# Key transposes in bursts of two over four PSUM banks; convolution taps and four condition blocks at later places

**Profiler page.** How to read it: one execution, slowest core, us unless ns; L and a number is a source line. 1 busy time by engine, 2 the same in 40 slices (tenths; PEclk the granted TensorE clock), 3 DMA queues, 4 the chain that set the end, 5 groups by cost and what they waited for, 6 DMA issues and landing times.

```text
span 1212.5 us, 28260 instructions
## 1 busy us (share of the span) xinstructions
PE 1177.5 (97%) x11603; PEld 1101.0 (91%) x11603; DVE 687.4 (57%) x1334; ACT 574.5 (47%) x736; POOL 421.1 (35%) x243
## 2 busy tenths in 40 slices
PE   8998999989999999999999999999999999999997
PEld 7998999979988787787789999999999999999997
DVE  3553444535544546633545548589999895683112
ACT  3643333223354444432333237676777775574443
POOL 1174656200000002200000002366677679606773
PEclk9999999999999999999999999999999999999998
DMA  9999999998899878899999998585857445455542
GB/s 320 317 349 296 348 345 365 358 384 304 285 324 312 275 251 290 260 369 337 334 372 354 302 284 290 201 286 164 280 169 251 141 156 184 136 171 162 165 140 95
DMA packets 242658, 325.17 MB, mean 268 GB/s; under 512 B 12436, under 2 KB 162788, under 8 KB 242116
## 3 DMA queue, kind: packets, MB, share of 16 engines
q1 hardware_dynamic: 218412, 284.60, 70.8%
q10 hardware_dynamic: 22470, 32.94, 8.2%
q0 software_dynamic: 1648, 5.82, 1.5%
HBM read 317.96 MB, written 7.06 MB: 268 GB/s over the span
## 4 chain that ended last, share of the span: by engine, by line
PE 79%; DMA 9%; DVE 5%; SPq 4%; issue 2%; ACT 1%; POOL 0%; DVEq 0%; ACTq 0%
PE PS L316 18%; PE PS L320 18%; PE PS L319 18%; DMA XR<-in_ada_w 9%; PE PS L418 5%; PE PS L1032 4%; SPq L396 3%; PE PS L1059 3%; PE PS L1290 2%; PE PS L718 2%; DVE PS L1818 2%; PE PS L719 2%; PE PS L720 2%; SPq L402 1%; PE PS L2022 1%
## 5 line engine op out<-in xcount | busy, mean ns | idle before, releaser
L316 PE MATMUL PS<-HH,WHI 128*128 128x288 f32 x1792 | 546.3, 305 | 7.6 <-issue 3.5
L320 PE MATMUL PS<-HH,WLO 128*128 128x288 f32 x1792 | 529.4, 295 | 0.0
L319 PE MATMUL PS<-HL,WHI 128*128 128x288 f32 x1792 | 529.2, 295 | 0.0
L310 POOL TENSOR_TENSOR WLO<-WRAW,WHI 128x1024 fp32r<-128x1024 f32 x155 | 373.2, 2423 | 335.0 <-ACT WHI L305 334.6
L305 ACT ACTIVATE WHI<-WRAW 128x1024 fp32r<-128x1024 f32 x272 | 284.6, 1055 | 346.8 <-PE PS L320 222.4
L316 PEld LDWEIGHTS PS<-HH,WHI 128*128 128x128 f32 x1792 | 337.8, 189 | 17.2 <-issue 13.7
L319 PEld LDWEIGHTS PS<-HL,WHI 128*128 128x128 f32 x1792 | 338.0, 189 | 0.0
L320 PEld LDWEIGHTS PS<-HH,WLO 128*128 128x128 f32 x1792 | 337.4, 188 | 0.2 <-issue 0.2
L310 DVE TENSOR_TENSOR WLO<-WRAW,WHI 128x1024 fp32r<-128x1024 f32 x117 | 144.6, 1238 | 134.1 <-ACT WHI L305 133.3
L1818 DVE SCALAR_TENSOR_TENSOR PS<-ACTS,CWT,PS 128x288 f32<-128x288 f32 x448 | 192.5, 514 | 4.2 <-ACT PS L1803 3.4
L718 PE MATMUL PS<-HH,WHI 128*128 128x288 f32 x384 | 115.3, 300 | 0.4 <-POOL WLO L310 0.4
(11 more groups left out here) (289 smaller groups left out, 929.6 us busy)
## 6 DMA issues: line engine op xcount, KB each, us to landing
XR<-in_ada_w SPq DMA_DIRECT2D x192, 512.0 KB, 8.9
WRAW<-in_c_w_in SPq DMA_DIRECT2D x96, 512.0 KB, 3.8
XR<-in_cache_b_k SPq DMA_DIRECT2D x128, 256.0 KB, 5.5
XR<-in_cache_b_v SPq DMA_DIRECT2D x128, 256.0 KB, 5.6
WRAW<-in_ab_w_in ACTq DMA_DIRECT2D x62, 512.0 KB, 7.0
WRAW<-in_ab_w_in SPq DMA_DIRECT2D x50, 512.0 KB, 7.7
WRAW<-in_ab_w_out SPq DMA_DIRECT2D x32, 512.0 KB, 9.7
WRAW<-in_c_w_out SPq DMA_DIRECT2D x32, 512.0 KB, 3.5
```

The source lines that it names most:

```text
L310: eng.tensor_tensor(WLO[:, c], WRAW[:, c], WHI[:, c].bitcast(F32), ALU.subtract).then_inc(w_lo[c], 1)
L316: first = pe.matmul(out, whi, HH[:, k, :], start=start, stop=False)
L319: pe.matmul(out, whi, HL[:, k, :], start=False, stop=False)
L320: return pe.matmul(out, wlo, HH[:, k, :], start=False, stop=stop)
```

**Old kernel.**

| | us |
|---|---|
| median of 3 runs | 1215.69 (1213.45 to 1216.23) |
| profiled execution, own time | 1214.23 |
| its span in the trace | 1212.5 |
| TensorE matmul busy in the span | 1177.5 (97%) |
| start and first projections, 0 to 34: TensorE busy | 29.92 |
| projections, 34 to 236: TensorE busy | 195.86 of 202 |
| prompt heads, 236 to 332: TensorE busy | 90.06 of 96 |
| key stage, 332 to 485: TensorE busy | 148.71 of 153 |

**Computes.**

```python
m = jax.nn.silu(c) @ ada_w[layer] + ada_b[layer]          # shift, scale, gate: 3 x 2048 each
h = rmsnorm(x, norm_g) * (1.0 + scale) + shift
u_a, v_a, z_a, q, k, v, z_b = jnp.split(h @ ab_w_in, idx, axis=-1)
# prompt: 8 heads of attention within 256 tokens
# samples: scores of q with 1024 cached keys (8 pages of 128) and the new ones
s = einsum('hqd,hqnkd->hqnk', q * scale, ks) - slopes * dist
# layer 1
glu = a * sigmoid(b); y = conv(concat([prev, glu]), c_conv_w) + c_conv_b   # 31 taps per channel
```

**Modification.** The load of the taps moves from the small loads of the start to behind the load of the second weight chunk, and their transposes and copy move behind projection chunk 12; four of ten warming products in the start are left out. Condition blocks 12 to 15 move from heads 0, 2, 4, 6 to heads 1, 3, 5, 7, and their read-out on DVE to heads 2, 4, 6, 8. In the key stage two groups of transposes are issued in a row, then two products; the groups use M2 and M3 and, for the second burst of a quarter, the accumulator pair that is idle, except in the first quarter of an even unit. Scores of two head pairs are issued together behind the first burst of a quarter.

```diff
@@ small loads, start
-            act.dma_start(CWROW, c_conv_w[0]...).then_inc(s_cw, 16)       # in small_loads
+            act.dma_start(CWROW, c_conv_w[0]...).then_inc(s_cw, 16)       # behind hi_load(act, 1)
-            pe.wait_ge(s_cw, 16)
-            for t in range(4):
-                last = pe.transpose(PS[:, M1, 124 * t:124 * t + 124], CWROW[:, t, :], IDENT[0:124, 0:124])
-            last.then_inc(s_cwt, 1)
             pe.wait_ge(xt_cp, KC)
-            keep_warm(pe, ACC[3], 10)
+            keep_warm(pe, ACC[3], 6)
@@ part_products, qkv_dve
+            if i == 12:
+                (the wait and the four tap transposes)
+                if i == 13:
+                    dve.wait_ge(s_cwt, 1)
+                    dve.tensor_copy(CWT[:], PS[:, M1, 0:KC * CW]...)
@@ prompt_pe, prompt_dve
-                if h in (0, 2, 4, 6):
+                if h in (1, 3, 5, 7):
                     ada_sum(pe, 12 + h // 2, 12 + h // 2, M1)
-                    ada_home(dve, 12 + h // 2, 12 + h // 2, M1)
+                if h in (2, 4, 6, 8):
+                    ada_home(dve, 11 + h // 2, 11 + h // 2, M1)
@@ key stage
+        def k_boundary(u, c):
+            return u % 2 == 0 and c == 0
+        def k_bank(u, c, g4):
+            if g4 < 2 or k_boundary(u, c):
+                return (M2, M3)[g4 % 2]
+            return bank_pair(NPART + 4 + u // 2 + 1)[g4 % 2]
@@ k_turn
-            if g >= 2:
-                pe.wait_ge((kt_a, kt_d)[g % 2], g // 2)
+            burst = g // 2
+            if g4 == 2 and c == 1 and u % 2 == 0:
+                pe.wait_ge(acc_free, NPART + 4 + u // 2)
+            if g4 >= 2 and k_boundary(u, c) or g4 < 2 and c == 1 and u % 2 == 0:
+                pe.wait_ge((kt_a, kt_d)[g % 2], burst)
+            elif burst >= 2:
+                pe.wait_ge((kt_a, kt_d)[g % 2], burst - 1)
@@ k_pe
-                    for g4 in range(4):
+                    for g4 in (0, 2):
                         k_turn(pe, u, c, g4)
+                        k_turn(pe, u, c, g4 + 1)
                         n, g = 16 + 2 * u + c // 2, 4 * (c % 2) + g4
-                        rest_part(pe, n, g, x_used[c] if g4 == 3 else None)
                         if g == 0 and n > 16:
-                            k_scores(pe, (n - 17) // 2, 2 * ((n - 17) % 2) + 1)
-                        if g == 6:
-                            k_scores(pe, u, c - 1)
+                            for x in range(2):
+                                k_scores(pe, (n - 17) // 2, 2 * ((n - 17) % 2) + x)
+                        rest_part(pe, n, g, x_used[c] if g4 == 2 else None)
+                        rest_part(pe, n, g + 1)
...
+            k_scores(pe, 7, 2)
             k_scores(pe, 7, 3)
```

More of the change, by code:

```diff
@@ L498, in start_act @@
             hi_load(act, 1)
+            act.dma_start(CWROW, c_conv_w[0].rearrange("w (k p) -> (w k) p", p=P).rearrange("(t r) p -> r t p", t=4)
+                         ).then_inc(s_cw, 16)
             act.dma_start(PTAB, page_table.rearrange("(a s) t -> a (s t)", a=1)).then_inc(s_ptab, 16)
@@ L518, in small_loads @@
             act.dma_start(VROWS2, ada_b.rearrange("l (k p) -> (l k) p", p=P)).then_inc(s_vec, 16)
-            act.dma_start(CWROW, c_conv_w[0].rearrange("w (k p) -> (w k) p", p=P).rearrange("(t r) p -> r t p", t=4)
-                         ).then_inc(s_cw, 16)
         XSQ = [A(HOFF, D), A(HOFF + D, D), A(HOFF, D, NS * DS)]
@@ L607, in start_dve @@
             link(dve, "dve", dve.tensor_copy(SLROW, PS[:, M2, 288:289]))
-            dve.wait_ge(s_cwt, 1)
-            dve.tensor_copy(CWT[:], PS[:, M1, 0:KC * CW].rearrange("p (w k) -> p k w", k=KC)).then_inc(s_setup_cp, 1)
-            dve.wait_ge(s_setup_cp, 3)
+            dve.wait_ge(s_setup_cp, 2)
             ada_home(dve, 0, 0, M0)
@@ L721, in part_products @@
                 last.then_inc((s_half, w_used)[pair], 1)
+            if i == 12:
+                pe.wait_ge(s_cw, 16)
+                for t in range(4):
+                    last = pe.transpose(PS[:, M1, 124 * t:124 * t + 124], CWROW[:, t, :], IDENT[0:124, 0:124])
+                last.then_inc(s_cwt, 1)
             if i in SUM_AT:
@@ L787, in qkv_dve @@
                     lows(dve, SUM_AT[i - 1])
+                if i == 13:
+                    dve.wait_ge(s_cwt, 1)
+                    dve.tensor_copy(CWT[:], PS[:, M1, 0:KC * CW].rearrange("p (w k) -> p k w", k=KC))
                 if i == 46:
@@ L1031, in k_turn @@
                     at = 512 * (2 * j2 + t) + P * ((2 * hh + h2) % 4)
-                    last = pe.transpose(PS[:, (M2, M3)[g % 2], (2 * h2 + t) * P:(2 * h2 + t + 1) * P],
+                    last = pe.transpose(PS[:, k_bank(u, c, g4), (2 * h2 + t) * P:(2 * h2 + t + 1) * P],
                                         XR[:, c, at:at + P], IDENT[:])
@@ L1042, in k_save @@
             if g % 2 == 0:
-                eng.activation(dst, PS[:, M2, :], ACT.Copy).then_inc(kt_a, 1)
+                eng.activation(dst, PS[:, k_bank(u, c, g4), :], ACT.Copy).then_inc(kt_a, 1)
             else:
-                eng.tensor_copy(dst, PS[:, M3, :]).then_inc(kt_d, 1)
+                eng.tensor_copy(dst, PS[:, k_bank(u, c, g4), :]).then_inc(kt_d, 1)
         def k_scores(pe, u, hh):
```

**Outcome.** The kernel now needs 1.3% less time.

The changed kernel takes 1197.24 us (median of 6 runs, 1195.24 to 1204.52) against 1213.84 us for the kernel before in runs beside it. The ratio is 0.9871, 95% interval 0.9842 to 0.99, so it is faster by 1.3%, some 16 us. The forecast was 1209 us.

A forecast was written before the change was run, and what follows sets the result against it. TensorE, busy 97% of the span, was taken to set the time in all three stages. Start 1, prompt heads 3 and keys 3 us sum to 7 us, so 1208.7 us, forecast as 1209 us; range 1203 to 1215 us.

The forecast's parts named there:

- the key stage, put at 3 us: Key stage: bursts alone give next to nothing, paired score groups 1.5 us, and TensorE's waits for key copies mostly go; net 3 us.
- the start, put at 1 us: Start: four tap transposes and four warming products leave the path to the first projection; up to 1.9 us earlier, 1 us counted.
- 3 us for the prompt heads: Prompt heads: condition blocks one head later find their weights landed; net 3 us gained.
- eight transposes in a row: Key stage: eight end after 1.04 us against 0.60 for four; the second four cost 0.44 us, as between products.
- a pair of score groups: Key stage: pairing the score groups saves perhaps 0.1 us a pair, 1.5 us in all.
- some would return at the even units: Key stage: at the four even-block boundaries the bursts share two banks, and some waits for key copies return.
- 3.6 + 1 - 1: Prompt heads: 3.6 us of weight waits gained, perhaps 1 us of slow restart, about 1 us lost ahead of own scores.
- the block of head 0: Prompt heads: this condition block waits 0.78 and 2.86 us for weights; one head later they have landed, 3.6 us gained.
- the 1 us lost ahead of the own scores: Prompt heads: the last block's read-out on DVE falls behind the last prompt take, ahead of the own scores; about 1 us lost.
- The slow TensorE: Prompt heads: slow restart of TensorE, perhaps 1 us gained besides the 3.6 us of waits.
- The strongest way to the other side: Key stage: buffers freed 9 us later, first key pages late, boundary bursts wait; gives back 7 us and 3 more: 1219 us.

**Why the prediction was right in direction and wrong in size.**

The forecast was 7 us faster and 1209 us; measured were some 16 us and 1197.24 us, below the range of 1203 to 1215 us. The direction and the three places were right. The steps that failed are two terms of the sum: the key stage, put at 3 us, and the start, put at 1 us. The third, 3 us for the prompt heads, lies within the interval of what was measured. The main cause of the outcome is that TensorE, busy for 97% of the span, loses less time in three stages: 6.8 us come from the key stage (interval 3.9 to 9.7), 4.1 us from the condition blocks at the later heads (1.7 to 6.4), 3.4 us from the start (1.2 to 5.7), each measured by a kernel with that part alone.

Keys, forecast 3 us, measured 6.8 us (ratio 0.9944) and 7.6 to 7.9 us of the stage. The forecast said that eight transposes in a row cost what they cost between products; that held (a burst with its two products takes 1.67 us, two separate groups 1.68). It priced a pair of score groups at 0.1 us saved, 1.5 us in all. That was less than half of what it saves. In the kernel before, a score group (L1059) stood between a product and the next transposes:

```profile
383.43 0.60 PE L1032 MATMUL PS<-IDENT,XR 128*128 128x128 f32 x4
...
384.36 1.07 PE L1059 MATMUL PS<-ACTS 128*32 128x256 f32 x16
385.36 0.66 PE L1032 MATMUL PS<-IDENT,XR 128*128 128x128 f32 x4
385.77 0.38 PE L316 MATMUL PS<-HH,WHI 128*128 128x288 f32 x1
```

Such a group cost 1.14 us: the next transposes began 1.09 us later than without it (385.36 - 383.43 = 1.93 us against 0.84), and were 0.05 us slower to hand over. In the changed kernel a burst with a pair behind it takes 3.73 us instead of 1.67, so a pair costs 2.06 us. It saves 2 x 1.14 - 2.06 = 0.22 us, and sixteen save 3.5 us. Another 3.7 us are waits, 4.2 us before and 0.5 us after; the forecast had seen 3.2 us of them and counted on about half, since some would return at the even units. Only one of 0.2 us did. That leaves 0.4 us of the 7.6 us without an account. Pairs alone, with two banks, brought 4.6 us of the stage and left 3.2 us of waits, now of transposes for banks. Bursts over four banks without pairs brought 1.9 us. Only both together bring the 7.6 us.

Heads, forecast 3 us (its own terms, 3.6 + 1 - 1, add up to 3.6), measured 4.1 us in time and 5.2 us of the stage. That the block of head 0 would find its weights one head later was right: its 3.64 us of waits are gone with this part alone, and 1.02 us of them is left in the changed kernel. So was the 1 us lost ahead of the own scores (0.97 us measured). The block before it, which is not moved, waited 1.61 us before, 0.85 us with this part alone and nothing in the changed kernel. In the other kernels its wait lies between 0 and 2.4 us whichever heads are used, so this part is not shown to belong to the change. The slow TensorE was undersized: with this part alone, waits of 5.3 us fell to 0.9 us, 1.0 us was lost, and the stage shrank by 5.2 us, which leaves about 1.8 us to the clock, where 1 us was forecast. The kernel before was granted 0.83 between 266 and 276 us, 1.00 with this part alone; 17% of these 10 us gives an estimate of 1.7 us. Window of before, with the granted clock third from the end:

```profile
266.00:276.00 10.00, 7.14 (x76) 6.38 (x68) 2.78 (x7) 2.43 (x6) 0.00 (x0) 0.83 1.06 385
```

Start, forecast 1 us of at most 1.9, measured 3.4 us with this part alone. At the end of the projections the traces agree: 234.8 to 238.0 us in the four with the old start, 231.9 to 234.3 us in the four without the transposes and fillers, about 4 us apart. The forecast saw only TensorE's work: four transposes and four fillers less, half of it lost again because the stage behind is full of transfers and waits 5.8 us for condition weights. Three things were otherwise.

First, the first projection came forward by 5.1 us, because without the 248 KB of taps the condition quarters landed in time: 2.3 us of waits went, and with them TensorE's slow stretch (granted 0.57 between 24 and 28 us before, 1.00 after). The forecast did not connect the moved load with these waits.

Second, most of this larger lead was lost behind, as the forecast said of its own, but for another reason, so that this was luck. With the tap load put back alone, the first projection started 3.8 us later, the projections ended no later (231.9 against 232.4 us), and the kernel took 1197.38 us against 1197.24. What ate the lead in the changed kernel was not transfers: TensorE's waits for condition weights in the projections were 4.0 us with the load moved and 3.9 us with it put back, but its waits for ACT, DVE and POOL were 3.4 us against 0.35 us. The longest, 2.25 us, was for a bank that ACT emptied late, because the load of the page table, issued directly behind the moved tap load, held ACT for 5.83 us (0.34 us before). So the load's new place is worth nothing that could be measured here; that no place would be is not shown.

Third, the waits for condition weights behind, which the forecast took as a loss, shrank. What stays, about 4 us at the end of the projections, goes with the transposes and fillers left out; which of the two was not separated. In the kernel before, the third condition block waited 3.69 us for its last quarter and TensorE was granted 0.91 in the 20 us around it:

```profile
96.56 1.93 PE L418 MATMUL PS<-XR,CT 128*32 128x128 f32 x32 [3.69 <-DMA XR<-in_ada_w]
```

With the tap load early but the transposes and fillers out, that wait was 1.98 us and the clock 1.00. Over all traces it was 3.3 to 4.1 us with the old start and 0 to 2.9 us without these transposes and fillers. Why a lead of 1.3 us brought the quarter 2.6 us earlier stayed open.

The strongest way to the other side, that the last condition block would free its buffers later and the first key pages land late, did not happen: the first key pages cost only one wait of 0.3 us.

**What to carry to other kernels.**

Price the changes of kind on TensorE, not only the instructions: a small group that stands between two other kinds pays at both ends, so issue two together when their inputs are ready. Then look for where the waits go: older inputs freed the scores, but only bursts over more banks freed the transposes. A lead won ahead of a stage counts only as far as it is still there at the stage's end, so measure there, and look at what the moved work holds up at its new place: here the issue of a load behind another held ACT, and with it a bank that TensorE needed.

**What the runs showed of the hardware.**

A key transpose lasts 272 ns at the median, but eight in a row end after 1.03 us, so by estimate they start about (1.03 - 0.27) / 7 = 0.11 us apart; the duration is not the price. The Trainium skill, "TensorE: Matmul & The Clock Gate", "Part 4: PE-mode transpose", gives about 275 ns for a bf16 one within a kernel; the fp32 ones here last as long. The same part of the Trainium skill says that the full clock does not engage for transposes; in the key stage, where bursts of eight alternate with six matmuls and with scores, the granted clock is 1.00, and in the start of the kernel before it is 1.00 from 10 to 20 us, where 48 transposes take 8.71 us on end. So the measurements here do not bear that sentence out.

A wait can cost more than its own length. With the tap load put back among the small loads of the start, a condition quarter waited 1.84 us, and the granted clock between 24 and 28 us was 0.57 on average, so TensorE stood at the lower level, 1.2 GHz, for most of it: the quarter took 1.94 us where the same 32 products took 1.08 us elsewhere. Without that wait the changed kernel ran the stretch at 1.00. The Trainium skill, "TensorE: Matmul & The Clock Gate", "Part 1: The HAM clock gate", names these two levels, and an idle stretch as what leads to the lower one; the trace agrees in this place. Not every wait of this length does it: the changed kernel waited 2.25 us at 35.98 us, and its granted clock from 34 to 54 us was 1.00; with the pairs of score groups taken apart the same wait was 2.08 us and the clock 0.91.

The second of two score groups in a row is cheaper than the first by far: 2.04 us for a pair, 1.18 us for one behind the same burst, so 0.86 us for the second.

The issue of a small load can hold its engine. The page table's load (0.2 KB) took ACT 0.34 us to issue in the kernel before, and 5.72 to 5.83 us in the three traces in which it stands directly behind the 248 KB load of the taps. What it waited for the traces do not show.
